# Matmuls on constants ahead of five waits in the first projection units of a decoder layer

### What is the reference?

```python
proj = jnp.einsum('bsd,de->bse', h_res, w_in[layer])
b_c, c_c, h_c, z_c, q, k, v, z_a = jnp.split(proj, 8, axis=-1)
conv_out = jax.nn.silu(z_c) * _short_conv(b_c, c_c, h_c, conv_w[layer])
attn_out = jax.nn.silu(z_a) * _stick_breaking_attention(q, k, v)
mix = jnp.concatenate([conv_out, attn_out], axis=-1)
sub = jnp.einsum('bse,ed->bsd', mix, w_out[layer])
h_res = _layer_norm(DEEPNORM_ALPHA * h_res + sub, ln_gain[layer], ln_bias[layer])
```

### What does the change do?

The warm-up is 16 products of 128x128 by 128x512 instead of 10. Ahead of five of the waits of units 0 and 1 stand further products of the same shape and operands, in the same accumulator: 6 ahead of piece 1 of unit 0, 12 ahead of its piece 2, 6 ahead of its piece 4, and 6 each ahead of pieces 0 and 4 of unit 1. They wait for nothing themselves. Nothing else differs.

```diff
-WARM_UP = 10
+WARM_UP = 16
+
+KEEP_BUSY = {(0, 1): 6, (0, 2): 12, (0, 4): 6, (1, 0): 6, (1, 4): 6}
...
                     if at == piece and loads:
+                        if (u, piece) in KEEP_BUSY:
+                            keep_busy(KEEP_BUSY[u, piece])
 
                         pe.wait_ge(split_done, splits_before(loads))
...
+            def keep_busy(count):
+
+                for _ in range(count):
+                    mm(o_acc[:, :, :], ones_row[:, 0:PART], ones_row[:, :], start=True, stop=True, skip_group_check=True)
...
-            for _ in range(WARM_UP):
-                mm(o_acc[:, :, :], ones_row[:, 0:PART], ones_row[:, :], start=True, stop=True)
+            keep_busy(WARM_UP)
```

### What does the profiler show before the change?

How to read it: one execution, slowest core, us unless ns; L and a number is a source line. 1 busy time by engine, 2 the same in 40 slices (tenths; PEclk the granted TensorE clock), 3 DMA queues, 4 the chain that set the end, 5 groups by cost and what they waited for, 6 DMA issues and landing times.

```text
span 353.3 us, 6864 instructions; the slowest of 8 cores (349.1 to 353.3 us)
## 1 busy us (share of the span) xinstructions
PE 328.7 (93%) x2914; PEld 220.7 (62%) x2914; DVE 220.7 (62%) x302; ACT 178.1 (50%) x272; POOL 87.0 (25%) x74
## 2 busy tenths in 40 slices
PE   5699789999999999999999999999996989889992
PEld 2474646857846884577758866888563667656440
DVE  2554637357457876685743445749779688968057
ACT  3453516456457786686452533333442766854112
POOL 3100000010112211222200006345836622325202
PEclk9599899999999999999999999999999899999997
DMA  6976944215002323002312210413153235300003
GB/s 152 249 212 198 263 135 148 93 61 180 2 0 61 121 59 121 0 21 102 121 27 95 55 66 2 180 59 128 58 175 90 90 121 178 98 25 1 2 0 119
DMA packets 11263, 34.16 MB, mean 97 GB/s; under 512 B 1504, under 2 KB 2528, under 8 KB 11232
## 3 DMA queue, kind: packets, MB, share of 16 engines
q1 hardware_dynamic: 11232, 33.71, 30.0%
HBM read 32.66 MB, written 1.05 MB: 95 GB/s over the span
## 4 chain that ended last, share of the span: by engine, by line
PE 59%; DVE 11%; issue 11%; POOL 9%; DMA 5%; ACT 2%; SPq 1%; DVEq 0%; POOLq 0%; ACTq 0%
PE proj L565 46%; POOL w_hi L1074 5%; POOL xt_hi L1074 4%; DMA raw<-in_w_blocks_dram 4%; PE arg L615 4%; PE o_acc L636 3%; PE arg L595 3%; DVE w_lo L851 2%; PE sums L610 2%; DMA raw<-in_x_blocks_dram 2%; PE arg L675 2%; DVE xt_lo L851 1%; DVE sp L902 1%; SPq L463 1%; ACT sp_hi L759 1%
## 5 line engine op out<-in xcount | busy, mean ns | idle before, releaser
L1064 POOL TENSOR_TENSOR wt_lo<-wt,wt_hi 128x64 f16<-128x64 f32 (+15 forms) x32 | 40.6, 1269 | 220.3 <-ACT wt_hi L779 220.3
L565 PE MATMUL proj<-w_hi,xt_hi 128*128 128x256 f16 x256 | 71.4, 279 | 5.5 <-DVE w_lo L851 5.5
L565 PE MATMUL proj<-w_hi,xt_lo 128*128 128x256 f16 x256 | 71.3, 278 | 0.0
L565 PE MATMUL proj<-w_lo,xt_hi 128*128 128x256 f16 x256 | 71.3, 278 | 0.0
L851 DVE SCALAR_TENSOR_TENSOR w_lo<-raw,w_hi 128x1024 f16<-128x1024 f32 (+2 forms) x36 | 55.1, 1554 | 15.3 <-ACT w_hi L702 7.8
L565 PE MATMUL proj<-xo_hi,w_hi 128*128 128x256 f16 (+1 forms) x192 | 54.3, 283 | 9.3 <-DVE k_lo L861 5.8
L565 PE MATMUL proj<-xo_lo,w_hi 128*128 128x256 f16 (+1 forms) x192 | 54.2, 282 | 0.0
L565 PE MATMUL proj<-xo_hi,w_lo 128*128 128x256 f16 (+1 forms) x192 | 54.2, 282 | 0.0
L565 PE MATMUL proj<-xt_hi,w_hi 128*128 128x512 f16 x128 | 48.6, 380 | 1.5 <-DVE k_lo L861 1.5
L565 PE MATMUL proj<-xt_hi,w_lo 128*128 128x512 f16 x128 | 48.5, 379 | 0.0
L565 PE MATMUL proj<-xt_lo,w_hi 128*128 128x512 f16 x128 | 48.5, 379 | 0.0
(11 more groups left out here) (103 smaller groups left out, 526.0 us busy)
## 6 DMA issues: line engine op xcount, KB each, us to landing
raw<-in_w_blocks_dram SPq DMA_DIRECT2D x30, 512.0 KB, 4.0
raw<-in_x_blocks_dram SPq DMA_DIRECT2D x14, 512.0 KB, 5.0
raw<-in_w_out_dram SPq DMA_DIRECT2D x8, 512.0 KB, 3.6
raw<-in_x_own_dram SPq DMA_DIRECT2D x4, 288.0 KB, 3.9
raw<-in_x_own_rows_dram SPq DMA_DIRECT2D x2, 512.0 KB, 5.0
out_dram<-raw SPq DMA_DIRECT2D x4, 256.0 KB, 2.0
raw<-in_x_blocks_dram SPq DMA_DIRECT2D x4, 128.0 KB, 5.2
raw<-in_w_blocks_dram SPq DMA_DIRECT2D x4, 128.0 KB, 4.3
```

The lines of the kernel that those rows point to most:

```text
L565: last = mm(proj[bank(u)][:, cols], lhs, rhs, start=start, stop=stop, skip_group_check=True)
L1064: nc.gpsimd.tensor_tensor(wt_lo[:, n % 2, :, c0:OWN], wt[:, :, c0:OWN], wt_hi[:, n % 2, :, c0:OWN], ALU.subtract).then_inc(wtl_done, 1)
```

### How fast was the old version?

| what | value |
|---|---|
| time, median of 3 runs | 356.56 us (356.17 to 356.9) |
| span of the profiled execution, slowest core (core 2) | 353.3 us (349.1 to 353.3 over the cores) |
| busy: TensorE, VectorE, ScalarE, GpSimd | 93%, 62%, 50%, 25% |
| cores 0, 1, 2: span; granted clock in 13 to 19 us; in 35 to 46 us | 351.2, 350.6, 353.3; 0.54, 0.56, 0.55; 1.00, 1.00, 0.84 |
| cores 3, 4, 7: the same | 349.2, 349.4, 349.1; 0.77, 0.74, 0.70; 1.00, 1.00, 1.00 |
| cores 5, 6: the same | 351.4, 352.0; 1.00, 1.00; 0.84, 0.84 |

### What happened to the run time?

New time over old: 1.0050, so close to no change.

Over 20 runs of each, the kernel with the change took 358.58 us (median) and the kernel before 356.26 us. Their ratio on record is 1.0050, 95% interval 1.0025 to 1.0074: slower by about 1.8 us (0.9 to 2.6).

A forecast was written before the change was run, and what follows sets the result against it. TensorE was taken to bound the kernel from 45.9 us on, input loads and splits before, with TensorE's first two units on the chain. 9.3 + 4.0 = 13.3 us instead of 11.9, about 1.2 later: 357.5 us, range 355.0 to 359.6.

The forecast's parts named there:

- The path: Units 0 and 1: TensorE's 84 products, 11.91 us, are on the chain; ScalarE's work after them lets the next weight loads start.
- The price of the additions: Last three additions in units 0 and 1: 18 products at 0.22 us each take 4.0 us.
- What they could cover: Waits at the last three additions: small; without them, at the fast clock, unit 1 would wait some 0.8 us in all.
- The sum for the stretch: 84 products of units 0 and 1: 9.3 + 4.0 = 13.3 us instead of 11.9, about 1.2 us later.
- The clock: Units 0 and 1: warm-up and first two additions fill idle time, clock stays high, 84 products take 9.3 us, 2.6 less.
- The evidence that was misread: Cores 5 and 6, same stretch: full clock already without additions, yet at 351.4 and 352.0 us no shorter than the others.
- The size: End of the 84-product stretch: about 1.2 us later, passed on by the loads behind it; 357.5 us predicted.
- The other side: Query unit and loads: core 2 keeps its clock, loads absorb the delay; some 1.5 us back, 355.0 us; faster 0.25.
- the first step: Before the query unit: unit 1's later end narrows the 2.23 us gap, so core 2 keeps its clock at 35 to 46 us.
- The second step: Loads behind unit 1: they absorb the delay of its later end; no separate size given.

### Why was the prediction right?

**The main cause.** The kernel became slower because 18 of the 42 added matmuls, the 6 ahead of each of the last three waits, stand where TensorE has almost nothing to wait for, on a chain that reaches the end. With only these 18 left out the kernel took 354.17 us, 0.3% under the kernel before (355.88 us on the same chip); with these 18 alone it took 359.69 us, 1.1% over it; with the whole change it is 0.5% over it. So the change is a gain of about 1.1 us (0.3 to 1.9; warm-up and first two additions) and a loss of about 2.9 us (the last three), +1.8 us in all.

**The path: right.** It was argued that the first two units, not only the loads, set the time: ScalarE copies unit 1's result before it converts the core's own tokens, and only then may the next weights be loaded. The runs show it: without the 18, with the whole change and with the 18 alone, the end of unit 1 moved by -1.1, +1.85 and +3.8 us (mean of eight cores) and the time by -1.1, +1.8 and +3.9 us; with the 18 doubled, and with a later gap filled, the time moved 0.8 and 0.9 us less than unit 1. And from the first scores to the end the slowest core took 302.05 us before and 302.07 us after: nothing from there on changed.

**The price of the additions: right.** It was put at 18 x 0.22 = 4.0 us, and they take 3 x 1.29 = 3.87 us at the full clock, 0.215 us each. What they could cover was put at 0.8 us; with them left out TensorE waits there 0.74 us on the mean of eight cores. The sum for the stretch, 13.3 us instead of 11.9, was measured as 13.24 us on the slowest core.

**The clock: right.** Warm-up and first additions were expected to fall into idle time and hold the clock, and they did: before, 15 to 33 of the first 96 products of each core ran at half speed, and now none; 24 products that had taken 5.10 us on the slowest core take 2.62. How it had been lost is seen in the kernel before: core 2 idled 1.67 and 1.20 us between the warm-up and the second stretch of products and ran at half speed from 9.04 us on, and on cores 5 and 6 the clock had not risen when the ten warm-up products ended (0.43 us each) and stayed at half speed until 16.9 and 17.1 us. The Trainium skill, TensorE: Matmul & The Clock Gate (HAM oscillation), describes a loss of this kind where short groups of matmuls alternate with waits for DMA. The trace agrees in the kind, with the half speed from 9.04 us on, but the two waits here were for VectorE's splits, and at 1.67 and 1.20 us they were shorter than the waits in the page's example.

**The evidence that was misread.** Cores 5 and 6 of the kernel before were said to have had the full clock in this stretch and to be no shorter for it, from a granted clock of 1.00 in their rows. They had not: their products stood 0.21 us apart until 16.9 and 17.1 us, and no core of that kernel was spared. So they showed nothing on what a full clock is worth; the run with only the longer warm-up and the first two additions did, and it is worth about 1.1 us. The forecast came out on the right side by its sum and not by these cores.

**The size: right within the noise.** The delay was forecast as 1.2 us and measured as about 1.8, with an interval of 0.9 to 2.6 that holds the forecast. The profiles suggest a reason why 1.2 was low. The forecast took its stretch from the slowest core, which had been at the low clock until 18.2 us; five others had left it at 15.8 to 17.1 us and so had less to win. Unit 1 was copied at 25.04 us on the slowest core, but at 23.6 to 24.5 us on those five, and after the change all eight copy it at 25.6 to 26.7: the mean moved by 1.85 us. The slowest core changes from run to run, so a mean over the cores looks the better base. That the 0.6 us between forecast and measurement come from this is argued, not shown. The predicted 357.5 us stands against a measured 358.58 (or 356.26 x 1.005 = 358.0), within the range given.

**The other side.** The way to a gain had two steps: with a later unit 1 the clock would hold through the query unit, and the loads would absorb the delay. In the profiled execution the first step looks as if it had happened: no product of the query unit ran at half speed on any core, where 16 or 17 had on each of three cores before. But with 8 more products behind the query unit, which leave everything up to there as it is, two cores lost the clock in it again; so this differs between executions, and the change is not shown to cause it. The second step did not happen, since the weight loads start when unit 1 has been copied and the own tokens converted: at 28.94 us on the slowest core instead of 27.72.

**What stays open.** In the profiled execution the slowest core lost another 1.69 us: it idled 3.63 us ahead of the unit before the first scores and then ran 9 of that unit's 24 products at half speed. With that gap filled the unit took 5.18 to 5.34 us on every core and the ratio was 1.0033 (1.0012 to 1.0055) instead of 1.0050 (1.0025 to 1.0074). These are too near to each other to say how much of the 1.8 us this loss is; it is not all of it.

### What carries over to other kernels?

Matmuls that only keep TensorE's clock up were free here only where the engine would have waited anyway. So read the length of each wait that is left at the clock that these matmuls restore, and put no more of them there than fit. Here 24 more products in gaps of 1.2 to 2.6 us were worth about 1.1 us; 18 more, once the clock was up and the waits 0.74 us in all, cost about 2.9. And where the time is that of the slowest of eight cores, size a term on all eight: unit 1 came 0.5 us later on the core that had been slowest in the profile before, and 1.85 us later on the mean.

### What did the runs show of the hardware that was not expected?

The profile can show a granted clock of 1.00 where its trace has no record of the clock, while TensorE runs at half speed. Core 5 of the kernel before, first its timeline, then the windows of the same core (us, then busy time of each engine, then granted clock, DMA share, GB/s):

```profile
1.38 4.45 PE L645 MATMUL o_acc<-wt_hi 128*128 128x512 f16 x10 [1.38 <-POOL wt_hi L1050]
...
13.45 0.42 PE L565 MATMUL proj<-w_lo,xt_hi 128*128 128x256 f16 x1
13.66 0.42 PE L565 MATMUL proj<-w_hi,xt_lo 128*128 128x256 f16 x1
...
18.19 0.27 PE L565 MATMUL proj<-w_hi,xt_lo 128*128 128x256 f16 x1
18.30 0.27 PE L565 MATMUL proj<-w_hi,xt_hi 128*128 128x256 f16 x1
```

```profile
14.00:16.00 2.00, 2.00 (x11) 1.35 (x10) 0.48 (x1) 0.00 (x0) 0.00 (x0) 1.00 0.84 260
...
18.00:20.00 2.00, 2.00 (x21) 1.70 (x19) 1.92 (x2) 1.50 (x2) 0.00 (x0) 1.00 0.93 359
```

Both windows say 1.00, and one holds 11 products, the other 21: those at 13.45 and 13.66 us stand 0.21 us apart, those at 18.19 and 18.30 us 0.11. The ten warm-up products take 4.45 us, 0.43 each, so the clock had not yet risen when they ended. The first clock record of this core begins at 16.88 us, just where its products become short, and that of core 6 at 17.14 us; on the other six cores the first one begins at 4.6 to 6.4 us. The windows ahead of it show 1.00 all the same. So there the spacing of equal products decides. The Trainium skill, TensorE: Matmul & The Clock Gate (Seeing it yourself), warns that clock events in a trace have been seen to be unreliable. What is seen here is less than that: a stretch without a record, not a wrong one.

Nor does the length of a gap tell the rest: how long TensorE idles does not decide by itself whether its clock falls. In the kernel before, core 2 idled 2.23 us ahead of the query unit and then ran 17 of its 48 products at half speed, all or most of the way; in the changed kernel core 2 idled 3.32 us ahead of unit 5 and ran all 24 at the full clock in 5.34 us, while core 3 idled 3.63 us and took 7.03.
